# Five FFN chunks from a bf16 scratch, and the second norm's transposes by DMA, in tiles 2 to 4 of a hybrid decoder block

**Trace summary.** One profiled execution on the slowest core, in us unless ns is written; L12 is line 12 of the kernel. 1 busy time (PEld: TensorE's weight loads), 2 busy tenths in 40 slices (PEclk: granted clock), 3 DMA queues, 4 the chain that ended last, 5 costly groups with the idle time before them and its releaser, 6 DMA issues.

```text
span 1875.1 us, 26896 instructions; the slowest of 8 cores (1869.2 to 1875.1 us)
## 1 busy us (share of the span) xinstructions
PE 1835.5 (98%) x8855; PEld 865.9 (46%) x9032; DVE 868.3 (46%) x1550; ACT 625.3 (33%) x1124; POOL 600.7 (32%) x733
## 2 busy tenths in 40 slices
PE   5999999999999999999999999999999999999998
PEld 2455444444445544444444554444444454444443
DVE  5536562344653555224554455423366356633325
ACT  3165143122426504222233641412222553231122
POOL 2526423122053551322114454223302354332120
PEclk9999999999999999999999999999999999999999
DMA  9995795586978678658787668757779657764652
GB/s 183 158 132 78 172 153 73 79 139 92 179 116 105 93 156 135 89 65 139 104 172 117 85 101 192 101 74 98 129 136 146 89 77 113 158 91 54 82 68 90
DMA packets 241204, 216.27 MB, mean 115 GB/s; under 512 B 97904, under 2 KB 225904, under 8 KB 240944
## 3 DMA queue, kind: packets, MB, share of 16 engines
q0 software_dynamic: 130896, 134.49, 53.8%
q1 hardware_dynamic: 110176, 80.07, 18.3%
HBM read 304.70 MB, written 17.83 MB: 172 GB/s over the span
## 4 chain that ended last, share of the span: by engine, by line
PE 95%; DMA 2%; issue 1%; DVE 1%; POOL 0%; ACT 0%; DVEq 0%; POOLq 0%; ACTq 0%; SPq 0%
PE ps L411 92%; DMA ring<-wall 2%; PE ps L417 1%; PE ps L458 1%; PE ps L459 1%; PE ps L467 1%; PE ps L446 0%; DVE mem L763 0%; DMA gx<-x 0%; ACT kx L584 0%; POOL scr L1015 0%; POOL ptmp L1015 0%; DVE stat L825 0%; DVE gx L779 0%; POOL stat L1001 0%
## 5 line engine op out<-in xcount | busy, mean ns | idle before, releaser
L411 PE MATMUL ps<-ring,hT 128*128 128x512 bf16 x2000 | 451.6, 382 | 5.2 <-DMA ring<-wall 2.3
L411 PE MATMUL ps<-sgh,ring 128*128 128x512 bf16 x2010 | 442.8, 379 | 2.0
L411 PE MATMUL ps<-ring,mem 128*128 128x512 bf16 x2005 | 441.7, 379 | 2.3
L789 DVE TENSOR_TENSOR gx<-ps,gx 128x512 f32<-128x512 f32 x320 | 219.0, 689 | 212.2 <-PE ps L411 212.0
L411 PEld LDWEIGHTS ps<-ring,mem 128*128 128x128 bf16 x2048 | 200.2, 98 | 241.8
L411 PEld LDWEIGHTS ps<-sgh,ring 128*128 128x128 bf16 x2048 | 200.1, 98 | 238.6
L411 PEld LDWEIGHTS ps<-ring,hT 128*128 128x128 bf16 x2048 | 199.5, 98 | 238.2 <-issue 8.8
L712 ACT ACTIVATE scr<-ps 128x512 f32<-128x512 f32 x256 | 152.9, 597 | 451.4 <-PE ps L411 451.4
L1041 POOL DMA_DIRECT2D ring<-wall x125 | 115.1, 921 | 585.3 <-PE ps L411 552.6
L411 PE MATMUL ps<-hT,ring 128*128 128x512 bf16 x1244 | 290.2, 379 | 1.8
L950 DVE TENSOR_TENSOR mem<-scr 128x512 bf16<-128x512 f32 x128 | 88.6, 692 | 353.1 <-ACT scr L712 353.1
(11 more groups left out here) (92 smaller groups left out, 1371.8 us busy)
## 6 DMA issues: line engine op xcount, KB each, us to landing
ring<-wall POOLq DMA_DIRECT2D x125, 1024.0 KB, 12.7
gx<-x SPq DMA_DIRECT2D x40, 512.0 KB, 7.5
out<-gx SPq DMA_DIRECT2D x31, 512.0 KB, 3.4
vzx<-x SPq DMA_DIRECT2D x24, 512.0 KB, 8.7
ring<-wpf POOLq DMA_DIRECT2D x3, 1024.0 KB, 7.4
cst<-ang SPq DMA_DIRECT2D x4, 512.0 KB, 10.8
rows<-rows SPq DMA_DIRECT2D x3, 512.0 KB, 11.3
uh<-rows SPq DMA_DIRECT2D x3, 512.0 KB, 13.8
```

Of the source, the lines that this page charges most:

```text
L411: ins = pe.matmul(out, lhsT=lhsT, rhs=rhs, start=i == 0, stop=i == len(pairs) - 1)
L789: dve.tensor_tensor(out=x_, in0=bank(*name)[:], in1=x_, op=ALU.add).then_inc(free(*name)[0], 1)
```

**Starting point.**

| | before |
|---|---|
| time, median of 3 runs | 1876.97 us (1876.68 to 2101.11) |
| profiled execution: its time, its span | 1876.64 us, 1875.1 us |
| spans of the 8 cores | 1869.2 to 1875.1 us |
| granted TensorE clock of the cores | 0.997 to 1.000 |
| busy: TensorE, VectorE, ScalarE, GpSimd | 98%, 46%, 33%, 32% |
| DMA queue of software loads, share of 16 engines | 134.49 MB, 53.8% |
| DMA queue of SyncE, share of 16 engines | 80.07 MB, 18.3% |
| products with the identity from `mem` (L417) | 256, 19.5 us busy |
| HBM read, written | 304.70 MB, 17.83 MB |

**Computes.**

```python
D_MODEL = 1024; BATCH = 8; SEQ = 4096; D_FF = 4 * D_MODEL
def hybrid_layer(x, ...):
    h = rmsnorm(x, ln_mix)
    z = h @ w_in            # 5,632 columns: q | k | v | g | pool | gate logits
    ...
    y_ret = (jax.nn.silu(g) * ret_n) @ w_ret_up       # ret_n: chunkwise retention, group norm
    y_pool = multiscale_pool(pu, pool_w, pool_scale) @ w_pool_up
    gates = jax.nn.sigmoid(gate_logits + b_gate)
    mixed = gates[..., :D] * y_ret + gates[..., D:] * y_pool
    x = x + mixed @ w_o
    h2 = rmsnorm(x, ln_mlp)
    x = x + jnp.square(jax.nn.relu(h2 @ w_up)) @ w_down
    return x
# out = rmsnorm(layer(x), ln_final)
```

**Change tried.** Tile 1 also writes the bf16 contents of the ring for chunks 16 to 20 (up 0, up 1 and the first of dn 0) to a DRAM scratch `kept`; tiles 2 to 4 read these five chunks from there, 1 MB in place of 2 MB each. A chunk that takes the place of a kept one in the ring waits for its store, which moves the loads of chunks 21 to 24 of tile 1 to other points of GpSimd's program. In tiles 2 to 4 the rows of the second norm are turned by eight DMA transposes of the SyncE queue in place of 64 products with the identity and their copies out of PSUM; TensorE waits for them ahead of each half of up 0. Chunks 19 and 20 of these tiles are asked for behind GpSimd's third square of up 0, no longer ahead of the first. SyncE's load of the row of the first norm's gains now stands behind the transposes.

```diff
--- before.py
+++ after.py
@@ -31,6 +31,9 @@
 C_UP = (16, 18, 22, 26)
 C_DN = (20, 24, 28, 30)
 FFN = (("up", 0), ("up", 1), ("dn", 0), ("up", 2), ("dn", 1), ("up", 3), ("dn", 2), ("dn", 3))
+
+
+KEPT = range(16, 21)
 
 
 def retention_steps():
@@ -124,14 +127,14 @@
         for tb in range(NTB):
             big("wo", s, tb, 0)
             big("wo", s, tb, 1)
-            if tb >= 2:
+            if s == 0 and tb >= 2:
                 little("n2", s, tb - 2)
         for kind, u in FFN:
             if kind == "up":
                 for half in range(2):
                     for n in range(8):
                         big("up", s, u, half, n)
-                        if u == 0 and half == 0 and n in (0, 2):
+                        if s == 0 and u == 0 and half == 0 and n in (0, 2):
                             little("n2", s, 6 + n // 2)
             else:
                 for tb in range(NTB):
@@ -155,6 +158,7 @@
     id_d = nc.dram_tensor("id", [128, 128], BF16, kind="ExternalInput").ap()
     pw_d = nc.dram_tensor("pw", [128, 512], F32, kind="ExternalInput").ap()
     wpf_d = nc.dram_tensor("wpf", [128, 4096], BF16, kind="Internal").ap()
+    kept_d = nc.dram_tensor("kept", [len(KEPT), 128, 4096], BF16, kind="Internal").ap()
     out_d = nc.dram_tensor("out", [SEQ, D], F32, kind="ExternalOutput").ap()
 
     with ExitStack() as es:
@@ -201,6 +205,8 @@
         l_ang = sem("l_ang")
         l_cf, l_id, l_pw, l_mix = sem("l_cf"), sem("l_id"), sem("l_pw"), sem("l_mix")
         t_n1 = [sem("t_n1_%d" % i) for i in range(NTB)]
+        t_n2 = [sem("t_n2_%d" % i) for i in range(NTB)]
+        st_kept = [sem("st_kept%d" % i) for i in range(len(KEPT))]
         t_q = [sem("t_q%d" % i) for i in range(NTB)]
         t_k = [sem("t_k%d" % i) for i in range(NTB)]
         t_g = [sem("t_g%d" % i) for i in range(NTB)]
@@ -324,6 +330,10 @@
                 sp.wait_ge(s_xn1, NTB * s + tb + 1)
                 sp.dma_start_transpose(out=hT[:, :, tb * 128:(tb + 1) * 128], in_=xn[tb % 2]).then_inc(t_n1[tb], 16)
 
+            def transpose_norm2(s, tb):
+                sp.wait_ge(s_xn2, NTB * s + tb + 1)
+                sp.dma_start_transpose(out=h2T[:, :, tb * 128:(tb + 1) * 128], in_=xn2[:, tb, :]).then_inc(t_n2[tb], 16)
+
             def transpose_q(s, tb):
                 sp.wait_ge(s_rot, 2 * NTB * s + 2 * tb + 1)
                 sp.dma_start_transpose(out=qT[:, tb], in_=qrot[:, tb, :]).then_inc(t_q[tb], 16)
@@ -380,6 +390,9 @@
                     sp.dma_start(out=wpf_d, in_=ring[C_POOL % NRING][:]).then_inc(st_fold, 16)
                 load_residual(s, 0)
                 load_residual(s, 1)
+                if s > 0:
+                    for tb in range(NTB):
+                        transpose_norm2(s, tb)
                 if s < NT - 1:
                     load_mix_row(s + 1)
                 if s < NT - 1:
@@ -553,10 +566,13 @@
                         for half in range(2):
                             if u == 0:
                                 for tb in range(4 * half, 4 * half + 4):
-                                    pe.wait_ge(*free("n2", s, tb))
+                                    if s == 0:
+                                        pe.wait_ge(*free("n2", s, tb))
+                                    else:
+                                        pe.wait_ge(t_n2[tb], 16 * s)
                             for n in range(8):
                                 cols(w[n // 4], n % 4, h2T, half, "up", s, u, half, n)
-                                if u == 0 and half == 0 and n in (0, 2):
+                                if s == 0 and u == 0 and half == 0 and n in (0, 2):
                                     norm2T(s, 6 + n // 2)
                     else:
                         w = [weights(s, C_DN[u]), weights(s, C_DN[u] + 1)]
@@ -699,7 +715,7 @@
                 step(s, *STEPS[n])
                 for tb in range(NTB):
                     norm2_a(s, tb)
-                    if tb >= 3 and tb % 2 == 1:
+                    if s == 0 and tb >= 3 and tb % 2 == 1:
                         evictT(h2T[:, :, (tb - 2) * 128:(tb - 1) * 128], "n2", s, tb - 2)
                 for kind, u in FFN:
                     if kind == "up":
@@ -711,7 +727,7 @@
                                 act.wait_ge(*full("up", s, u, half, n))
                                 act.activation(out=scr[:, (n % 4) * 512:(n % 4 + 1) * 512], in_=bank("up", s, u, half, n)[:],
                                                func=AF.Relu).then_inc(free("up", s, u, half, n)[0], 1)
-                                if u == 0 and half == 0 and n == 2:
+                                if s == 0 and u == 0 and half == 0 and n == 2:
                                     evictT(h2T[:, :, 7 * 128:TT], "n2", s, 7)
                     else:
                         for tb in range(NTB):
@@ -937,10 +953,11 @@
                     add_rows(tb, 1, "wo", s, tb, 1)
                     if tb >= 1:
                         norm2_b(s, tb - 1)
-                    if tb >= 2 and tb % 2 == 0:
+                    if s == 0 and tb >= 2 and tb % 2 == 0:
                         evictT(h2T[:, :, (tb - 2) * 128:(tb - 1) * 128], "n2", s, tb - 2)
                 norm2_b(s, NTB - 1)
-                evictT(h2T[:, :, 768:896], "n2", s, 6)
+                if s == 0:
+                    evictT(h2T[:, :, 768:896], "n2", s, 6)
                 for kind, u in FFN:
                     if kind == "up":
                         for half in range(2):
@@ -1027,6 +1044,10 @@
                 pool.wait_ge(*free("pool", s, half, cb))
                 pool.tensor_tensor(out=mixedT[:, cb, half * HT:(half + 1) * HT], in0=m1, in1=m2, op=ALU.add).then_inc(s_mix, 1)
 
+            def keep(c):
+                pool.wait_ge(l_ring[c % NRING], 16 * (c // NRING + 1))
+                pool.dma_start(out=kept_d[c - KEPT[0]], in_=ring[c % NRING][:]).then_inc(st_kept[c - KEPT[0]], 16)
+
             def load(s, *chunks):
 
                 for c in chunks:
@@ -1037,7 +1058,14 @@
                         pool.wait_ge(*full(*last_group(p - NRING)))
                     if p == C_POOL + NRING:
                         pool.wait_ge(st_fold, 16)
-                    src = wpf_d if p > NCH and p % NCH == C_POOL else wall_d[p % NCH]
+                    if p - NRING in KEPT:
+                        pool.wait_ge(st_kept[p - NRING - KEPT[0]], 16)
+                    if p > NCH and p % NCH == C_POOL:
+                        src = wpf_d
+                    elif p > NCH and p % NCH in KEPT:
+                        src = kept_d[p % NCH - KEPT[0]]
+                    else:
+                        src = wall_d[p % NCH]
                     pool.dma_start(out=ring[p % NRING][:], in_=src, max_dma_last_dim=2048).then_inc(l_ring[p % NRING], 16)
 
             load(0, 0)
@@ -1082,25 +1110,44 @@
                         mix(s, half, cb)
                         if half == 1 and cb == 3:
                             load(s, 16)
-                load(s, 17, 18, 19, 20)
-                c = 21
+                load(s, 17, 18)
+                if s == 0:
+                    load(s, 19, 20)
                 for kind, u in FFN:
                     if kind == "dn":
                         if s < NT - 1 and u in (1, 2):
                             for tb in range(4 * u - 4, 4 * u):
                                 norm1_rstd(s + 1, tb)
-                        load(s, c, c + 1)
-                        c += 2
+                        load(s, C_DN[u] + 5, C_DN[u] + 6)
                         continue
                     for half in range(2):
                         for n in (0, 2, 4, 6):
                             rt = scr[:, (n % 4) * 512:(n % 4 + 1) * 512]
                             pool.wait_ge(*free("up", s, u, half, n))
                             pool.tensor_tensor(out=aT[u % 2][:, n, half * HT:(half + 1) * HT], in0=rt, in1=rt, op=ALU.mult).then_inc(s_a2P, 1)
-                            if half == 1 and n == 2:
-                                load(s, c)
-                    load(s, c + 1)
-                    c += 2
+                            if s > 0 and u == 0 and half == 0 and n == 4:
+                                load(s, 19, 20)
+                            if s > 0 and half == 1 and n == 2:
+                                load(s, C_UP[u] + 5)
+                            elif s == 0:
+                                if u == 0 and half == 1 and n == 2:
+                                    keep(16)
+                                if u == 1 and half == 0 and n == 2:
+                                    keep(18)
+                                if u == 1 and half == 1 and n == 0:
+                                    load(s, 22)
+                                if u == 1 and half == 1 and n == 4:
+                                    keep(19)
+                                if u > 1 and half == 1 and n == 2:
+                                    load(s, C_UP[u] + 5)
+                    if s > 0 or u > 1:
```

(7 more changed lines are left out.)

**Effect.** Change in run time: -0.58%.

The changed kernel took 1866.48 us (median of 5 runs) against 1877.0 us: the ratio is 0.9942, 95% interval 0.9928 to 0.9957, or 10.9 us less. The profiled execution took 1865.33 us, with a span of 1863.8 us against 1875.1 us. (The highest time of each kernel, 2143.5 us after and 2101.1 us before, is an execution in which a die as a whole runs at a lower clock; the ratio leaves them out.)

The account below looks back on a forecast made before the run. The prediction took TensorE, busy for 98% of the span, to bound the kernel. From 1877.0 us it took 10.9 us for transposes removed and added 0.5 us for new waits: 1866.6 us, range 1862 to 1876.

Parts of the forecast that it names:

- The main term: Second norm of tiles 2 to 4: 24 groups of eight transposes come off TensorE's path, 10.9 us gained.
- VectorE's and ScalarE's copies out of PSUM: Copies of the second norm's transposes, tiles 2 to 4: forecast as off the path, so no gain from removing them.
- The price of a group, 0.45 us,: Output projection: eight transposes cost 0.45 us, from a 3.91 us row block with two product groups of 1.73 us each.
- The new wait: FFN's first half, tiles 2 to 4: TensorE waits 0 to 1 us a tile for DMA transposes of blocks 0 to 3.
- The room ahead of the first half of the FFN: From block 3's rows, written by 718.5 us, to the projection's end near 725.8: 7.3 us for its DMA transpose.
- The fourth and fifth chunk: FFN, tiles 2 to 4: asked for some 8 us in, they have 19 us against 12.7 for a full load.
- lighter and later loads make room: Chunk loads, tiles 2 to 4: halving bytes pays nothing by itself but makes room; no separate size given.
- The way to the other side: DMA transposes land 7 us late in each of three tiles, tile 1's stores cost 5 us: 1892 us; no separate chance.
- The stores of tile 1: Tile 1's FFN: stores of 11.9 us hold chunk 21 until about 32 us in; it lands near 45, needed at 55.

**Why the prediction was right, and which of its steps were not.**

The forecast was 1866.6 us, by 10.9 us for transposes taken off TensorE less 0.5 us for new waits; 1866.48 us were measured. The main term held. That the two agree to 0.1 us is luck: the sum lacked 1.0 us of gain and took 0.5 us for waits that did not come, the slowest core began its first output projection 0.9 us later, and the executions themselves spread from 1865.3 to 1867.7 us.

**The main cause.** TensorE bounds this kernel, and in tiles 2 to 4 it no longer does 24 groups of eight products with the identity. From one output projection to the next it takes 454.55 us where it took 458.51, on every core. With the transposes put back on TensorE and the scratch and the moved loads kept, it took 458.52 us and the kernel 1877.8 us, a ratio of 1.0003: the whole gain is theirs, and it comes only with the loads as changed (below). VectorE's and ScalarE's copies out of PSUM went too. VectorE's was off the path, as it stood 0.55 us for TensorE behind it, and TensorE's own terms below fill the tile's gain, so that nothing is left for the copies.

**The price of a group, 0.45 us,** was read from the distance of two groups in the output projection (3.91 us less two product groups of 1.73 us), not from the busy time. It held. The busy time of the 256 such products, 19.5 us or 0.61 us a group, would have promised 14.6 us, since it counts the overlap of a group with its neighbours. The Trainium skill, "TensorE: Matmul & The Clock Gate", Part 4: PE-mode transpose, gives about 275 ns for one 128 x 128 transpose in a kernel. As the duration of one, that is near this trace, whose mean is 219 ns; but in a row of eight they overlap, and one costs 0.45 / 8 = 0.056 us, which decides here.

**A term that the sum lacked.** The forecast gave a tile eight groups of 0.45 us, 3.6 us; a tile gained 3.96 us. TensorE had also stood 0.39 us ahead of the transposes of row block 6, inside the first up slice, because its rows came late. With blocks 6 and 7 alone put back on TensorE, the tile lost 1.72 us again: two groups of 0.45 us and a stall of 0.83 us. The 3.96 us make 11.9 us over three tiles, where the sum had 10.9; the slowest core got 11.3 us of it in the profiled execution, as its first output projection began 0.9 us later (240.53 against 239.67 us), a difference of the start that cores of one kernel show among themselves (233.8 to 239.7 us before).

**The new wait, put at 0 to 1 us a tile** (of which the sum took 0.5 us for all three), did not come: no core's waits name the transposes. The room ahead of the first half of the FFN was put at 7.3 us and is 7.9: block 3's rows were written at 718.9, its transpose was issued at 719.0 and landed 3.1 us later, and the FFN began at 726.9. The fourth and fifth chunk were asked for 10.6 us into the FFN, not 8, and TensorE did not wait for them.

**That lighter and later loads make room** was said in the prediction without a number of its own, and was worth more than anything else in the sum. With the DMA transposes alone, and the loads of before, the kernel took 1889.9 us, 12.8 us more than before the change. The way to the other side was thus real (it was put at 1892 us), but at another place: the prediction looked at blocks 0 to 3 and the first half of the first up slice, and the time was lost ahead of its second half (3.8 to 6.3 us in 23 of the 24 tiles of the eight cores, and 1.3 to 2.9 us more behind each, at the lower clock), where blocks 5 to 7 landed beside two loads of 2 MB asked for at that moment. The room there is even larger, 9.6 us after the change, and was not enough beside those loads. It is read from these rows of the second tile after the change: the last rows are written at 731.1 us, and TensorE comes for them 64 products behind 726.88, at 740.7.

```profile
729.85 1.28 DVE L779 SCALAR_TENSOR_TENSOR mem<-gx,stat,rows 128x1024 bf16<-128x1024 f32 x1
```

```profile
726.88 55.42 PE L424 MATMUL ps<-sgh,ring 128*128 128x512 bf16 x256
```

The Trainium skill, "DMA: Bandwidth & Descriptors", Issuing engines are not separate DMA queues, says that DMAs of SyncE and GpSimd run on the same 16 DMA engines and interleave. The traces agree that the one holds the other up: beside those loads the transposes of blocks 5, 6 and 7 took 12.0, 15.3 and 10.7 us to land, the last two at 744.4 and 745.4 us, just behind the second load (744.2 us); after the change, with no load asked for beside them, they took 3.0 to 3.1 us.

**Size or moment?** Both, and each nearly suffices. With the five chunks at full size but the last two asked for inside the FFN, the kernel took 1867.7 us (ratio 0.9953), with waits of 0.3 to 1.2 us ahead of the first half on half of the cores. With small chunks asked for early the ratio was 0.9961 (1866.9 to 1874.2 us), with waits of 0.2 to 1.5 us ahead of the second half, and once of 5.1 us. The change as a whole has a ratio of 0.9942, and the intervals of the three overlap: what the traces show apart, the times do not.

**The stores of tile 1** were forecast to hold chunk 21 until 32 us into the FFN. A store landed in 5.2 us in the median where 11.9 had been taken from another store. Chunk 21 was asked for 29.8 us in without a wait for a store, by its place in GpSimd's program; GpSimd stood for a store once, 1.9 us, ahead of chunk 24. Tile 1 kept its 458.51 us.

**What to carry to other kernels.**

Price work on a saturated TensorE by the distance between its neighbours in the timeline, with the stalls around it, and not by busy time. When a step moves from TensorE to the DMA queues, find for each half of what consumes it when its last input is written and when it is wanted, and look at which loads are asked for in between: here two loads moved by ten us, and five halved, were the difference between a gain of 11 us and a loss of 13, and either one alone left a gain of 7 to 9 us. A part of a change that is worth nothing alone can carry the part that gains, so take it away from the full change as well as trying it alone.

**What the runs showed of the hardware.**

A long stall of TensorE cost more than its length. On the slowest core of the kernel with the DMA transposes and the loads of before, after waits of 4.4 to 5.6 us, weight loads came every 0.43 us in place of 0.21, the clock's lower level of 1.2 GHz, for some 3 to 5 us. That added 1.3 to 2.6 us to each wait. Behind a wait of 1.5 us, with the small loads asked for early, the products ran at full clock.

A DMA transpose asked for while a load is on its way landed behind it. In the second tile of that kernel the transposes of blocks 6 and 7 landed 0.2 and 1.2 us behind a load that was asked for at 727.5 and took 16.7 us; after the change, with the loads asked for later, the same two took 3.0 and 3.1 us from issue to landing. Such transposes also hold up SyncE's queue: the issue of one took 5.4 us in place of 1.2, and eight took 31.8 us from first to last issue, where after the change they took 23.4, the pace at which their rows came. What in the DMA engines delays a transpose so, whether the packets of the loads ahead of it or the share of the queues, was not told apart.
